# Transposing half of the x tiles by DMA in a decoder layer

**Profiler page.** The page is one execution under the profiler, slowest core; times in us unless marked ns, Lnnn a source line. Parts: engine busy times, 40 slices in busy tenths (PEclk is TensorE's granted clock), DMA queues, the critical chain, the costliest instruction groups (busy, mean ns, idle before and its releaser), DMA issues.

```text
span 1409.8 us, 21423 instructions; the slowest of 8 cores (1401.0 to 1409.8 us)
## 1 busy us (share of the span) xinstructions
PE 1335.7 (95%) x6832; PEld 634.8 (45%) x6832; DVE 648.3 (46%) x911; ACT 365.9 (26%) x773; POOL 242.4 (17%) x437
## 2 busy tenths in 40 slices
PE   4999999999999999999998887999989999999996
PEld 3444445554444444454443443444434444444442
DVE  1321144511112653678785888666633453111354
ACT  2111211122231015636454434433211001111000
POOL 1432100100100010232232233222300000000000
PEclk9999999999999999999999999999999999999998
DMA  7799977787967749242239446877993324444031
GB/s 149 105 164 166 140 139 153 154 132 127 145 111 150 181 92 187 37 78 75 76 86 269 147 142 179 146 170 122 189 190 60 90 90 128 82 76 74 13 108 60
DMA packets 100027, 175.60 MB, mean 125 GB/s; under 512 B 55888, under 2 KB 59984, under 8 KB 97616
## 3 DMA queue, kind: packets, MB, share of 16 engines
q0 software_dynamic: 23184, 77.08, 36.0%
q1 hardware_dynamic: 76448, 96.10, 25.4%
q10 hardware_dynamic: 288, 1.05, 0.2%
HBM read 199.30 MB, written 39.39 MB: 169 GB/s over the span
## 4 chain that ended last, share of the span: by engine, by line
PE 88%; DMA 4%; issue 3%; ACT 3%; DVE 2%; POOL 0%; DVEq 0%; POOLq 0%; SPq 0%; ACTq 0%
PE ps L402 84%; PE ps L410 2%; DMA arena<-wf_in 2%; DMA arena<-cols 1%; DMA arena<-k2s 1%; PE ps L1227 1%; PE ps L1171 1%; DVE arena L482 0%; ACT arena L1044 0%; DVE arena L530 0%; DVE arena L499 0%; ACT L1022 0%; ACT L1018 0%; DVE arena L526 0%; ACT arena L1018 0%
## 5 line engine op out<-in xcount | busy, mean ns | idle before, releaser
L402 PE MATMUL ps<-arena 128*128 128x512 bf16 (+2 forms) x6048 | 1289.0, 374 | 29.2 <-ACT arena L1018 6.4
L402 PEld LDWEIGHTS ps<-arena 128*128 128x128 bf16 x6048 | 582.6, 99 | 697.3 <-issue 55.4
L679 DVE SCALAR_TENSOR_TENSOR arena<-arena,ps 128x512 bf16<-128x512 f32 x176 | 121.0, 687 | 388.5 <-PE ps L402 380.0
L655 ACT ACTIVATE arena<-ps 128x512 f32<-128x512 f32 x132 | 78.7, 596 | 276.2 <-PE ps L402 276.2
L482 DVE SCALAR_TENSOR_TENSOR arena<-arena,ps 128x512 f32<-128x512 f32 x128 | 87.7, 685 | 135.7 <-PE ps L402 132.0
L711 POOL DMA_DIRECT2D arena<-wf_in x88 | 47.8, 544 | 489.2 <-PE ps L402 485.1
L526 DVE SCALAR_TENSOR_TENSOR arena<-arena 128x1024 f32<-128x1024 f32 x64 | 84.1, 1314 | 54.9 <-POOL arena L514 54.8
L499 DVE BATCH_NORM_STATS2 arena<-arena 128x6 f32<-128x512 f32 x128 | 88.4, 690 | 12.7 <-DVE arena L482 12.4
L512 POOL TENSOR_SCALAR arena<-arena 128x1 f32<-128x1 f32 x64 | 17.1, 267 | 382.8 <-DVE arena L505 382.6
L530 DVE SCALAR_TENSOR_TENSOR arena<-arena 128x1024 f32<-128x1024 f32 x64 | 81.8, 1279 | 1.0 <-DVE arena L526 0.7
L660 ACT ACTIVATE arena<-ps 128x512 f32<-128x512 f32 x44 | 26.3, 597 | 132.4 <-PE ps L402 132.4
(11 more groups left out here) (98 smaller groups left out, 522.3 us busy)
## 6 DMA issues: line engine op xcount, KB each, us to landing
arena<-wf_in POOLq DMA_DIRECT2D x88, 512.0 KB, 7.4
resid<-arena SPq DMA_DIRECT2D x48, 512.0 KB, 3.7
arena<-resid SPq DMA_DIRECT2D x48, 512.0 KB, 4.7
arena<-wf_out POOLq DMA_DIRECT2D x44, 256.0 KB, 11.2
out<-arena SPq DMA_DIRECT2D x16, 512.0 KB, 2.6
arena<-x SPq DMA_DIRECT2D x14, 512.0 KB, 5.2
arena<-lngb SPq DMA_DIRECT2D x10, 512.0 KB, 10.9
arena<-wmi POOLq DMA_DIRECT2D x4, 1024.0 KB, 20.5
```

Of the source, the lines that this page charges most:

```text
L402: ins = e.matmul(out, l, r, start=(i == 0), stop=(i == n - 1))
L655: e.activation(sg[n % 2], ps(key), AF.Silu).then_inc(free(key), 1)
L679: e.scalar_tensor_tensor(H[:, j, tg * TG:(tg + 1) * TG], sg[n % 2], factor, ps(uk), ALU.mult, ALU.mult).then_inc(free(uk), 1)
```

**Starting point.**

| what | before |
|---|---|
| time, median of 2 runs | 1408.01 us (1407.53 to 1408.5) |
| the profiled execution's own time | 1411.37 us |
| its span on the slowest core, core 7 | 1409.8 us |
| spans of the 8 cores | 1401.0 to 1409.8 us |
| mean granted TensorE clock, core by core | 0.983 to 0.989 |
| TensorE busy | 1335.7 us, 95% of the span |
| ScalarE busy | 365.9 us, 26% |
| moved by DMA | 175.60 MB |
| DMA transposes | 48 |

**Computes.**

```python
def _swiglu(h, w_in, w_out):
    gate, up = jnp.split(h @ w_in, 2, axis=-1)
    return (jax.nn.silu(gate) * up) @ w_out

h = x
h = _layernorm(ALPHA * h + 0.5 * _swiglu(h, w_ffn1_in[l], w_ffn1_out[l]), ln1_g[l], ln1_b[l])
h = _layernorm(ALPHA * h + _parallel_mixer(h, w_mix_in[l], ...), ln2_g[l], ln2_b[l])
h = _layernorm(ALPHA * h + _memory_attention(h, mem, ...), ln3_g[l], ln3_b[l])
h = _layernorm(ALPHA * h + 0.5 * _swiglu(h, w_ffn2_in[l], w_ffn2_out[l]), ln4_g[l], ln4_b[l])
```

**Change tried.** Tiles 8 to 15 no longer pass through TensorE, PSUM and ScalarE. SyncE waits for each tile's load and issues a DMA transpose from xb to XT, with a semaphore for each tile. Waits that went by the transposes' PSUM banks now go by these semaphores, among them that for the loads of mem, which go into the buffers of tiles 12 and 13.

```diff
--- before.py
+++ after.py
@@ -147,7 +147,7 @@
 def bank_table():
 
     plan = []
-    for tt in range(NT):
+    for tt in range(8):
         plan.append((t_x(tt), 4 + tt % 2, ("x", tt)))
     for f in range(2):
         for half in range(2):
@@ -574,8 +574,22 @@
                 e.wait_ge(sem(f"z_load{tt}"), 16)
                 e.tensor_copy(xb[tt], zt[tt]).then_inc(sem("x_cast"), 1)
 
+        def x_tr_sp(e):
+
+            for tt in range(8, NT):
+                yield t_x(tt)
+                e.wait_ge(sem(f"x_load{tt}"), 16)
+                e.dma_start_transpose(out=XT[:, :, tt * 128:(tt + 1) * 128], in_=xb[tt % 8]).then_inc(sem(f"x_tr{tt}"), 16)
+
+        def x_done(e, tt):
+
+            if tt < 8:
+                e.wait_ge(free(("x", tt)), after(("x", tt)))
+            else:
+                e.wait_ge(sem(f"x_tr{tt}"), 16)
+
         def x_tr_pe(e):
-            for tt in range(NT):
+            for tt in range(8):
                 yield t_x(tt)
                 key = ("x", tt)
                 if tt == 0:
@@ -615,7 +629,7 @@
                     if s in (0, 2):
                         for t in range(t0 // 128, t0 // 128 + 4):
                             if f == 0:
-                                e.wait_ge(free(("x", t)), after(("x", t)))
+                                x_done(e, t)
                             else:
                                 xt_done(e, 32 + t)
                     e.wait_ge(sem(f"f{f}_wi{ld % 4}"), 16 * (ld // 4 + 1))
@@ -739,7 +753,7 @@
         def prep_load_pool(e):
             for ti in range(2):
                 yield t_prep(0) - 30.0 + ti
-                e.wait_ge(full(("x", 12 + ti)), after(("x", 12 + ti)))
+                e.wait_ge(sem(f"x_tr{12 + ti}"), 16)
                 e.wait_ge(sem("band_st"), 16)
                 e.dma_start(out=xb[4 + ti], in_=mem_d[ti * 128:(ti + 1) * 128, :]).then_inc(sem(f"mem{ti}"), 16)
             for ld in range(9):
@@ -942,7 +956,7 @@
             e.dma_start(out=band_d, in_=bstage).then_inc(sem("band_st"), 16)
             yield t_prep(4)
             for tt in (12, 13, 14, 15):
-                e.wait_ge(full(("x", tt)), after(("x", tt)))
+                e.wait_ge(sem(f"x_tr{tt}"), 16)
             for ti in range(2):
                 e.wait_ge(full(("prep", ti)), after(("prep", ti)))
             e.dma_start(out=poolw_f, in_=poolw_d).then_inc(sem("poolw"), 16)
@@ -1453,7 +1467,7 @@
 
         @block.sync
         def _(e):
-            weave(ln_gain_sp(e), const_sp(e), ln_load_sp(e), ln_store_sp(e), ln_tr_sp(e), prep_store_sp(e), mix_load_sp(e))
+            weave(ln_gain_sp(e), const_sp(e), ln_load_sp(e), ln_store_sp(e), ln_tr_sp(e), x_tr_sp(e), prep_store_sp(e), mix_load_sp(e))
             for b in range(4):
                 e.wait_ge(sem(f"z_store{b}"), 16 * 16)
     return nc
```

**Predicted.** The prediction took TensorE to bound this stage and later ones: 1408 us minus 4.5 us of removed transposes plus 0.5 us of stall gives 1404 us, with a range of 1400 to 1411 us.

**After the run.** Slower: a run takes 0.86% more time than it did.

The change made the kernel slower: 1422.37 us in the median of 11 runs against 1410.32 us for the kernel before, run beside it, a ratio of 1.0086 (95% interval 1.0065 to 1.0106). All eight cores lost their 64 TensorE transposes, but their spans now lie far apart, from 1398.0 to 1420.8 us. The eight-core program is now and then disturbed on one die; such runs are left out of every ratio here and of the experiments' times, which leaves three runs for one experiment and two for another.

What follows compares the result with a forecast made beforehand.

Steps and rivals of the forecast that it cites:

- TensorE sets the pace: First half of the first FFN: the chain of waits from 134 to 179 us is nothing but TensorE.
- The gain of 3.6 to 4.9 us for 64 transposes less: First half of the first FFN: eight tiles at 0.45 or 0.61 us of TensorE each, all on the path.
- ScalarE's copies are worth nothing: First half of the first FFN: ScalarE's copies are not on the chain, so removing them earns nothing.
- the price of a transpose: DMA engines, first FFN's first half: 3 us of all engines for one tile's transpose, 24 us for eight.
- the stall that was to remain: TensorE, first FFN's first half: most delay from transposes fits, leaving a stall of about 0.5 us in all.
- 4.5 to 6.7 us of slack: FFN weight loads: landing in 10.6 to 12.8 us, needed 17.3 us after issue; a transpose pair takes about 6 us.
- a backlog with 1416 us: Transposes pile up in full DMA engines; weight loads land after 20 us, TensorE stalls about 3 us in four load pairs.

**Why the prediction was wrong.**

The forecast was 1404 us, 4 us less than before; the change cost 0.86% instead and took 1422.37 us.

**The main cause.** In part of the stage, DMA transposes beside casting loads slow the DMA engines far beyond what their bytes would, and the weight loads of the FFN steps, which share these engines, came too late for TensorE. On the slowest core the packets of eight transposes took 47.1 us of all 16 engines, weight loads landed after up to 31.8 us (a load issued at 155 us), and TensorE stood idle for 18.6 us. With the same 256 KB copied untransposed in 256-byte rows the waits on the slowest core were gone and the ratio was 0.9978; with six of eight transposes held until the steps were over it was 0.9981. The change itself has 1.0086.

**What was right.** That TensorE sets the pace, and where the danger lay: in DMA engines already 99.1% busy before, with weight loads that have 17.3 us from issue to need. The gain of 3.6 to 4.9 us for 64 transposes less is in keeping with the copy run, where 0.22% of 1410 us is 3.1 us, with an interval from 0.1 to 6.1 us. That ScalarE's copies are worth nothing was read from the chain; no run takes them apart from the transposes.

**The step that failed: the price of a transpose.** The forecast took 3 us of all engines for one, 24 us for eight, from a best landing of 3.0 us. Measured over eight tiles it was 27.1 us (28.5% of 95 us, core 6) to 47.1 us (core 3). On core 3 the 3 us held from 125 to 155 us: a 256-byte packet took 46 ns of an engine, 3.0 us for a tile. It failed from 155 to 187 us, where a packet took 198 ns, 13.1 us for a tile. With nothing beside it a packet took 21.8 ns (43.1% x 10 us x 16 / 3168, from the run with one transpose in flight at a time), as much as a packet of a plain copy beside the loads.

The kernel before had signs of this, on its slowest core. Its transposes landed after 3.0 to 5.4 us from 590 to 725 us, with no casting load there, and after 7.7 to 21.6 us from 895 to 1016 us, among casting loads (us, min/median/max):

```profile
DMA to landing us min/median/max: 3.0/4.2/5.4
...
DMA to landing us min/median/max: 7.7/10.9/21.6
```

And from 540 to 550 us, beside casting loads, a packet took 117 ns (54.0% x 10 us x 16 / 739):

```profile
q1 hardware_dynamic: 739, 0.19, 54.0%
```

**And with it the stall that was to remain.** The forecast set a pair of transposes (6 us) against 4.5 to 6.7 us of slack, let most of it fit and left 0.5 us of stall in its sum. On the slowest core it was 18.6 us. Even at the forecast's own price the first pair moved a weight load from 10.6 to 12.8 us to 19.85 us, 3.4 us of wait. Then delays stopped adding up as shares of a fixed rate: from 155 to 187 us the engines were jammed and moved 72 GB/s, where before the change they moved 153 (110 to 170 us), weight loads, x loads and transposes all took over 30 us, and the load that TensorE needed next took 31.77 us, a wait of 15.2 us. The prediction's own counter-case, a backlog with 1416 us, had the right mechanism; the stalls were two instead of four, and the second five times as long as assumed.

**The sum for core 3.** By the end of the stage this core was 19.4 us late: the same 1488 matmuls begin at 246.88 us instead of 227.46 us. Waits of 18.6 us, less 3.6 to 4.9 us of transposes, make some 14 us. Some 3 us more come from the clock behind the two waits: the granted clock was 0.51 from 187 to 190 us, which costs 1.5 us, and 0.87 over the 13 us from the end of the first wait, which costs 1.7 us. Another 1.1 us was there before the stage, where the steps begin at 35.37 us instead of 34.26 us. That closes the sum within about 1 us, though these are two executions. Three cores escaped with 2.3 to 5.0 us of waits, and a kernel's time is that of its slowest core.

**The rival that fell.** GpSimd issues its DMAs in order, and its load of mem now waits 28.8 us for the transpose of tile 12, which looks costly. But that wait began after both late weight loads had been issued. With it taken away, by loading mem into the buffers of earlier tiles, the kernel took 1.0214 of the time before: the block had kept 2 MB of further casting loads out of the jam. On three cores of that run TensorE also stood idle for 15.3 to 19.8 us while a packet of instructions was on its way for 11.5 to 12.7 us.

**What stays open.** Why a packet of a transpose takes 34 to 46 ns in one stretch beside casting loads and 198 to 310 ns in another. The number of transposes in flight does not settle it: the 310 ns were measured with one at a time, in a run with a ratio of 1.0042. What in the transposing costs the time is not shown either, nor whether loads that do not cast would suffer in the same way.

**What to carry to other kernels.**

Moving work from a busy TensorE to "idle" DMA pays only if the DMA engines have room in that very stage; look at their share there and at the slack of the loads that TensorE awaits. Price a DMA transpose from rows in which it runs beside the same kind of loads, not from its best landing, and leave room: here the price rose more than fourfold from one stretch to the next. If a kernel is to use DMA transposes for work with a late deadline, put them where no awaited load is in flight, and mind what stands behind them in the in-order queue that issues them.

**What the runs showed of the hardware.**

A transpose by DMA is as cheap as a copy only in quiet. The Trainium skill, "Advanced Engine Details and Errata", section "X-Bar Transpose (TRN2)", says that transposing DMAs are as fast as regular ones. The trace agrees with nothing else in flight (21.8 ns a 256-byte packet, a tile landed after 3.1 us) and disagrees beside casting loads: 46 ns and then 198 ns on the slowest core, and up to 310 ns in the run with one transpose at a time, against 21.8 ns for plain copies among the same loads. The measurement decides here.

A DMA share of 100% does not mean that bytes move. With the copies the 16 engines moved 166 GB/s at a share of 98.4% (110 to 185 us); with the transposes they moved 72 GB/s at 136% (155 to 187 us). Read the share and the GB/s together.

A late landing is not the same as a high price. Copies in 256-byte rows landed after 21.4 us and cost little; the same bytes in 2 KB rows landed after 8.5 us. Where the engines were full, the packets of both queues came in similar numbers (2089 and 1876 on the slowest core from 125 to 155 us), which fits a tile's 1056 small packets taking turns with the larger ones of the loads.
